# The order of half-height matmuls in a gated linear attention stage: alternating partition halves against one half at a time

**Profile.** How to read it: one execution, slowest core, us unless ns; L and a number is a source line. 1 busy time by engine, 2 the same in 40 slices (tenths; PEclk the granted TensorE clock), 3 DMA queues, 4 the chain that set the end, 5 groups by cost and what they waited for, 6 DMA issues and landing times.

```text
span 1095.3 us, 13905 instructions
## 1 busy us (share of the span) xinstructions
PE 1043.3 (95%) x5748; PEld 816.5 (75%) x5748; DVE 412.8 (38%) x743; ACT 361.7 (33%) x639; POOL 95.8 (9%) x108
## 2 busy tenths in 40 slices
PE   7998999999999999999999898999986999999995
PEld 6787987999999797887999786688865544454442
DVE  6834331424434546323233544232266111222223
ACT  6735421222222154211211566221120111544543
POOL 1000000000000000000000000000001122444433
PEclk9999999999999989999999999999995999999998
DMA  9670300111113225321644631543218979596821
GB/s 365 197 178 24 111 1 20 39 40 40 39 40 83 59 76 178 112 96 40 212 155 155 250 116 64 206 173 111 103 64 313 396 295 420 210 414 236 338 93 56
DMA packets 88408, 167.48 MB, mean 153 GB/s; under 512 B 19026, under 2 KB 60306, under 8 KB 81428
## 3 DMA queue, kind: packets, MB, share of 16 engines
q1 hardware_dynamic: 75380, 141.15, 36.4%
q0 software_dynamic: 12960, 25.39, 6.6%
HBM read 145.05 MB, written 43.29 MB: 172 GB/s over the span
## 4 chain that ended last, share of the span: by engine, by line
PE 85%; DVE 7%; ACT 5%; issue 2%; DMA 1%; POOL 0%; POOLq 0%; SPq 0%; ACTq 0%; DVEq 0%
PE G L1437 15%; PE G L1344 12%; PE G L1346 11%; PE G L1345 11%; PE G L820 10%; PE G L842 5%; PE G L824 3%; PE T L812 2%; PE T L1454 2%; PE G L847 1%; PE G L1485 1%; PE T L1675 1%; PE G L1697 1%; ACT arena L2014 1%; DVE arena L2159 1%
## 5 line engine op out<-in xcount | busy, mean ns | idle before, releaser
L1344 PE MATMUL G<-act_hi,w_hi 128*128 128x344 f32 x672 | 220.3, 328 | 4.6 <-DVE w_lo L2073 4.0
L1345 PE MATMUL G<-act_lo,w_hi 128*128 128x344 f32 x672 | 216.3, 322 | 0.0
L1346 PE MATMUL G<-act_hi,w_lo 128*128 128x344 f32 x672 | 216.2, 322 | 0.0
L1437 PE MATMUL G<-wt,act_hi 128*128 128x512 f32 x512 | 141.4, 398 | 1.0 <-ACT arena L1817 0.6
L1344 PEld LDWEIGHTS G<-act_hi,w_hi 128*128 128x128 f32 x672 | 128.0, 190 | 8.9 <-DVE w_lo L2073 4.3
L1345 PEld LDWEIGHTS G<-act_lo,w_hi 128*128 128x128 f32 x672 | 127.9, 190 | 0.0
L1346 PEld LDWEIGHTS G<-act_hi,w_lo 128*128 128x128 f32 x672 | 127.8, 190 | 0.0
L820 PE MATMUL G<-wring,misc 128*128 128x512 f32 x256 | 114.8, 602 | 1.2 <-ACT misc L889 1.2
L1437 PEld LDWEIGHTS G<-wt,act_hi 128*128 128x128 f32 x512 | 95.0, 188 | 23.5 <-ACT arena L1817 0.9
L712 POOL DMA_INDIRECT misc<-d_h,tidx x20 | 20.5, 1026 | 891.5 <-DVE tidx L1033 833.2
L820 PEld LDWEIGHTS G<-wring,misc 128*128 128x128 f32 x256 | 48.4, 194 | 56.5 <-issue 56.5
(11 more groups left out here) (362 smaller groups left out, 1472.0 us busy)
## 6 DMA issues: line engine op xcount, KB each, us to landing
wring<-in_w_gate_dram SPq DMA_DIRECT2D x16, 1024.0 KB, 10.9
wring<-in_w_up_dram SPq DMA_DIRECT2D x16, 1024.0 KB, 13.9
wring<-in_w_down_dram SPq DMA_DIRECT2D x16, 1024.0 KB, 16.5
arena<-in_w_in_dram SPq DMA_DIRECT2D x24, 512.0 KB, 3.9
arena<-in_x_prompt_dram SPq DMA_DIRECT2D x16, 512.0 KB, 7.1
d_x<-arena SPq DMA_DIRECT2D x16, 512.0 KB
arena<-in_cache_mem_k_dram SPq DMA_DIRECT2D x8, 1024.0 KB, 5.7
arena<-in_w_k_dram SPq DMA_DIRECT2D x8, 512.0 KB, 6.3
```

The lines of the kernel that those rows point to most:

```text
L1344: pe.matmul(out, a_hi, b_hi, start=first, stop=False)
L1345: pe.matmul(out, a_hi, b_lo, start=False, stop=False)
L1346: return pe.matmul(out, a_lo, b_hi, start=False, stop=last)
L1437: ins = pe.matmul(OUT[t % 2][0:r, c, :], a[:, k, c0:c0 + r], wt[:, j + half, c * 512:(c + 1) * 512], start=(k == 0 and half == 0 and a is ...
```

**Starting point.**

- time, median of 3 runs: 1096.35 us (1095.15 to 1097.2)
- profiled execution: its time, its span: 1097.2 us, 1095.3 us
- PE busy: 1043.3 us (95% of the span)
- DVE, ACT, POOL busy: 412.8, 361.7, 95.8 us
- chain that ended last, by engine: PE 85%, DVE 7%, ACT 5%, issue 2%
- mean granted TensorE clock: 0.972 of full speed

**Reference program.**

```python
q_i = qf * jnp.exp(b - b_mid)
k_i = kf * jnp.exp(b_mid - b)
A = jnp.einsum('bhnid,bhnjd->bhnij', q_i, k_i)
A = jnp.where(causal, A, 0.0)
o_intra = jnp.einsum('bhnij,bhnjv->bhniv', A, vf)
...
dS = jnp.einsum('bhncd,bhncv->bhndv', k_dec, vf)
def step(S, inp):
    dS_n, dec_n = inp
    return dec_n[..., None] * S + dS_n, S
...
o_inter = jnp.einsum('bhncd,bhndv->bhncv', qf * jnp.exp(b), s_prev)
o = o_intra + o_inter
```

**Patch.** Three loops of TensorE change the order of the same matmuls. In `ga`, the half `q` becomes the outer loop and the block `k` the inner one. In `gso`, `q` becomes the outermost loop, so that 16 samples' matmuls on one half are followed by 16 on the other. In `go`, where the order was two full matmuls, eight 64x64 ones with the halves alternating, and two full ones, each head now runs as one full matmul followed by its two 64x64 ones on one half, heads in the order 0, 2, 1, 3. The accumulation of each head starts with the full matmul throughout.

```diff
                     c0 = t * P
-                    for k in range(QB):
-                        for q in range(2):
+                    for q in range(2):
+                        for k in range(QB):
                             ins = pe.matmul(T[:, q, k * P:(k + 1) * P], kT[q * DK:(q + 1) * DK, k, c0:c0 + P],
                                             qT[q * DK:(q + 1) * DK, k, c0:c0 + P], start=True, stop=True)
                     ins.then_inc(s["a_mm"], 1)
@@
-                    for k, inside in ((0, True), (0, False), (1, False), (1, True)):
-                        if inside:
-                            for q in range(2):
-                                h = 2 * k + q
-                                ins = pe.matmul(heads_out[:, q, k, :], Am[t % 2][:, q, k, :], vtm[:, t, h * DV:(h + 1) * DV],
-                                                start=(k == 0), stop=(k == 1))
-                            continue
+                    for h in (0, 2, 1, 3):
+                        q, k = h % 2, h // 2
+                        pe.matmul(heads_out[:, q, k, :], Am[t % 2][:, q, k, :], vtm[:, t, h * DV:(h + 1) * DV], start=True, stop=False)
                         for c in range(2):
-                            for q in range(2):
-                                pe.matmul(heads_out[c * CHUNK:(c + 1) * CHUNK, q, k, :],
-                                          qe[q * DK:(q + 1) * DK, k, c0 + c * CHUNK:c0 + (c + 1) * CHUNK],
-                                          S[q * DK:(q + 1) * DK, (2 * t + c) % 4, k, :], start=(k == 1), stop=(k == 0))
+                            ins = pe.matmul(heads_out[c * CHUNK:(c + 1) * CHUNK, q, k, :],
+                                            qe[q * DK:(q + 1) * DK, k, c0 + c * CHUNK:c0 + (c + 1) * CHUNK],
+                                            S[q * DK:(q + 1) * DK, (2 * t + c) % 4, k, :], start=False, stop=True)
                     ins.then_inc(s["a_o"], 1)
@@
-                    for k in range(QB):
-                        for b in range(DB):
-                            for q in range(2):
+                    for q in range(2):
+                        for k in range(QB):
+                            for b in range(DB):
                                 ins = pe.matmul(T[:, q, k * DB + b:k * DB + b + 1], S0[q * DK:(q + 1) * DK, k, b, :],
                                                 qT[q * DK:(q + 1) * DK, k, SEQ + b:SEQ + b + 1], start=True, stop=True)
```

**Predicted.** The prediction took TensorE as the bound where the change acts. Scores step 2.5, output step 2.9 and decode step 3.0 summed to +8.4 us, giving 1104.8 us, with a range of 1099.5 to 1112 us.

**Effect.** Slower: a run takes 1.7% more time than it did.

| | before | after |
|---|---|---|
| time, median | 1096.36 us | 1114.59 us (1112.86 to 1115.4) |
| ratio | | 1.0172, 95% interval 1.0161 to 1.0184 |
| span of the profiled execution | 1095.3 us | 1111.1 us |

The change makes the kernel 18.2 us slower, and 15.8 us of it can be laid out between the two traces.

The account below looks back on a forecast made before the run.

Parts of the forecast that it names:

- That TensorE is the bound and gains or losses pass straight to the end: Whole changed stretch: the chain of waits runs unbroken through TensorE, so what these matmuls gain or lose moves the end directly.
- Scores step, forecast +2.5 us: Scores step: only the middle pair still overlaps, three slots of 0.32 us for two; +0.31 us a tile, 8 tiles.
- Output step, forecast +2.9 us: Output step: loss only from six more full/small switches per tile, each draining the array, estimated 60 ns; 8 tiles.
- Decode step, forecast +5.3 us less 2.3 us that the clock would give back: Decode step: nearly doubles on one half at a time, +5.3 us; about 2.3 us return through the clock, net +3 us.
- The give-back: Projection matmuls behind the decode step: if the clock returns at the same time, slow ones are displaced, about 2.3 us back.
- The rival: All three steps: halved cost belongs to the small tile, durations stay, 1096.4 us; chance of a time within 0.2%: 0.12.

**Why the direction was right and the size wrong.**

The forecast was 1104.8 us with 1112 us as its upper end; the kernel took 1114.59 us instead of 1096.36 (ratio 1.0172, interval 1.0161 to 1.0184). The main cause is the output step. Going from two full matmuls, eight 64x64 ones and two full ones to four rounds of one full and two small, it costs 1.46 us more in each of 8 tiles, 11.7 of the 15.8 us between the two traces; with this step alone changed the kernel took 1107.17 us beside 1097.06. Two things make up the 1.46 us. Six more changes between the full and the 64x64 tile take 1.07 of them: with two more changes a tile and nothing else lost, a tile took 0.36 us more. The other 0.39 are a difference, and fit that each group of small matmuls now uses only one half of the partitions: four instructions on one half take as long, 0.37 us, as eight on both, 0.38. Most of the remainder is the decode step, 10.85 us instead of 5.63.

- **That TensorE is the bound and gains or losses pass straight to the end: right.** The span grew by 15.8 us: -0.35 ahead of the tiles, +11.66 in the tiles, +5.22 in the decode step and -0.8 behind it. What the two changed steps lost came out at the end.

- **Scores step, forecast +2.5 us: wrong, 0.** It takes 0.65 us for eight instructions in both orders. With the output step changed and the scores step left alternating, a tile took 20.40 us, with both changed 20.41. The step that failed is that only the middle pair could overlap if the half is outermost. Four instructions on one half and then four on the other still start in pairs, 13 ns apart. With the small matmuls of the output step in blocks of four on one half and four on the other, and the decode step in such blocks too, the kernel took 1097.2 us beside 1097.06 for the kernel before, timed again (ratio 1.0009, interval 1.0000 to 1.0019). So work of the other half is started ahead of its place. The reach is short: in the decode step with all 16 samples' matmuls of one half first, and with eight first, exactly four pairs stand at each change of half.

- **Output step, forecast +2.9 us: the mechanism was partly right, the size wrong, 11.7 us.** The changes between full and 64x64 matmuls were named, at an estimated 60 ns each, for which no row was given. A kernel with two more changes a tile, and every small group still on both halves, grew by 0.36 us a tile, so a change costs 0.18 us. Six more changes are 1.07 us a tile, 8.6 us in all. The trace before held the price: the full weight load behind the small ones idled 1.4 / 8 = 0.17 us, and the four full instructions behind them took 0.64 us where the four ahead took 0.45. The forecast took 0.64 / 4 = 160 ns for the rate of a full instruction; that figure contains a change, and the rate is 0.45 / 4 = 0.11 us. The Trainium skill, page "TensorEngine Tiling (Array Packing)", section "Key Properties", says that a change of tiling mode drains TensorE; the trace agrees, with 24 such waits of 0.17 us in the output step after and 8 before. The rest, 1.46 - 1.07 = 0.39 us a tile or 3.1 us, is worked out as a difference and fits the lost second half; no run had all eight changes with both halves in use. With four tiles of the array in use, eight small instructions took 0.38 us; with two, on one half, four took 0.37. The forecast had ruled this loss out, because the state update ran at the same 38 ns an instruction "though neighbours there stay on one half". That reading failed: each of its blocks on one half was short enough for the other half to be started beside it, so its rate showed four tiles at work, not two. The output step's small matmuls in such blocks, eight instructions on one half and then eight on the other, also took 0.61 us, with starts at the same distances (0, 6, 26, 33, 160 ns and so on).

- **Decode step, forecast +5.3 us less 2.3 us that the clock would give back: the first right, the second wrong.** The step grew by 5.22 us. That it came so close is in part luck: 22 instructions ran before the clock fell, against 14 places before, and with 14 the step would have taken an estimated 0.8 us more. Halves alternating, it ran two instructions side by side; half outermost, one by one, every 111 ns at 2.4 GHz and every 213 ns at 1.2 GHz. The give-back assumed that the clock would return at the same distance from the idle time. It stayed at 1.2 GHz for 13.6 us instead of 10.2, so that behind the step it lasted 5.2 us instead of 6.1, and the stretch from the step's end to the program's end got only 0.8 us shorter. The low stretch varied even where the decode step alternated: 10.2 us in the kernel before, 6.8 with the output step alone changed and 6.8 with two more changes of tile size a tile. With the half outermost it was 13.6 or 17 us. So a give-back could not be read off one trace, and what sets the length of the low stretch stays open. With the decode step alone changed the kernel took 1102.3 us beside 1097.06. That it is the half and not the PSUM bank was shown with neighbours on one half but on alternating banks and a drain between the halves: 12.64 us for the step, single file throughout.

- **The rival, that the halved cost belongs to the small tile and not to the order: its duration came true in the scores step alone.** The reason there is another, the early start of the other half. It was built on the same reading of the state update. For the long runs of the decode step it was wrong by a factor of two, and it said nothing of the changes of tile size, the largest term.

The medians lie 18.2 us apart and the two spans 15.8. The remaining 2.4 us lie in which executions were profiled. A time is about 1.9 us above its span in every run, so the profiled execution after took an estimated 1113.0 us, 1.6 below the median, and the one before took 1097.2 us, 0.8 above it. The executions after range from 1112.86 to 1116.55 us; why they differ is left open.

The Trainium skill, page "TensorE: Matmul & The Clock Gate", section "The mechanism", says that weight loads for the other rows are pulled ahead while matmuls start strictly in program order. The starts here differ: after the change the scores step's second matmul instruction starts 13 ns behind the first, while the first four in program order use the same 64 rows and would follow some 111 ns apart, as they do in the decode step. The half of an instruction is not in the records, but the unchanged 0.65 us of the step says the same without it.

**What to carry to other kernels.**

Count the changes between full and partial tiles first: each cost 0.18 us here, more than one and a half full-height 128-column fp32 instructions at 0.11 us, so small matmuls belong together even where that splits an accumulation. Keep blocks on one half of the rows short; strict alternation is not needed. Two fp32 matmuls at a time cost nothing in the scores step and four next to nothing in the output step (0.61 us against 0.60); in the decode step four cost 4 places on 32, eight 20 and sixteen 28. Before taking a row's rate as that of one half, ask what of the other half could run beside it.

**What the runs showed of the hardware that was not expected.**

- Work of the other row half starts ahead of its place: pairs in the scores step with four instructions of one half first, and four pairs at each change of half in longer blocks. The decode step took 5.63 us alternating, 5.61 us in blocks of four matmuls, 9.96 us in blocks of eight and 10.85 us in blocks of sixteen. The times hide part of the cost, since the clock fell at different points. Counted in places (one start of a single instruction or of a pair) they are 32, 36, 52 and 60, of which 14, 24, 14 and 22 ran at 2.4 GHz.
- A matmul with a single moving column and 64x128 weights keeps its half for 111 ns an instruction at 2.4 GHz, about the same as one with 128 moving columns (110 to 113 ns between starts on a half in the scores step, behind a first distance of 213 ns), and 213 ns at 1.2 GHz.
- The stretch at the lower clock outlasted the decode step in every kernel: granted clock 0.50 for 10.2 us before, 13.6 us after, and 6.8 us with only the output step changed, though the decode step there was that of before.
